# State-space quads: the sum of two state halves and the gate product move from VectorE to GpSimd

**Profile.** How to read it: one execution, slowest core, us unless ns; L and a number is a source line. 1 busy time by engine, 2 the same in 40 slices (tenths; PEclk the granted TensorE clock), 3 DMA queues, 4 the chain that set the end, 5 groups by cost and what they waited for, 6 DMA issues and landing times.

```text
span 1217.1 us, 18894 instructions
## 1 busy us (share of the span) xinstructions
PE 1029.1 (85%) x7000; PEld 619.4 (51%) x7001; DVE 543.2 (45%) x1000; ACT 335.2 (28%) x457; POOL 224.8 (18%) x298
## 2 busy tenths in 40 slices
PE   6899999958999779999980599999999997899900
PEld 1454444325767564444450366666666664566600
DVE  5646786858999952122226121221221221112258
ACT  3616655655444422101120011111111111111133
POOL 2000011221313100113324221111111211012150
PEclk9999999988999889989975699999999999899955
DMA  9722356611231238001016876867717299789474
GB/s 352 275 74 70 122 155 190 167 33 45 51 86 42 57 90 320 27 26 34 18 70 245 309 269 213 304 246 258 250 47 255 58 330 330 265 303 336 143 265 160
DMA packets 100898, 209.68 MB, mean 172 GB/s; under 512 B 7976, under 2 KB 37304, under 8 KB 100480
## 3 DMA queue, kind: packets, MB, share of 16 engines
q1 hardware_dynamic: 83616, 163.33, 38.8%
q0 software_dynamic: 14672, 44.84, 11.8%
q10 hardware_dynamic: 2576, 1.07, 0.5%
HBM read 175.90 MB, written 26.49 MB: 166 GB/s over the span
## 4 chain that ended last, share of the span: by engine, by line
PE 78%; DVE 10%; DMA 5%; issue 3%; ACT 2%; POOL 2%; SPq 0%; POOLq 0%; DVEq 0%; ACTq 0%
PE bank L1565 11%; PE bank L1592 11%; PE bank L1574 11%; PE bank L1527 9%; PE bank L1357 6%; PE bank L1349 6%; PE bank L1329 3%; PE bank L1387 3%; PE bank L1417 3%; PE bank L1481 2%; PE bank L1294 2%; DMA arena<-w 2%; DMA arena<-w_mod 2%; PE bank L1545 2%; PE bank L1517 1%
## 5 line engine op out<-in xcount | busy, mean ns | idle before, releaser
L787 ACT ACT_TABLE_LOAD x40 | 51.3, 1283 | 438.7 <-PE bank L1565 438.7
L1565 PE MATMUL bank<-arena 128*64 128x256 f32 x1280 | 150.4, 389 | 13.0 <-DMA arena<-w 11.1
L1574 PE MATMUL bank<-arena 128*64 128x128 f32 x2560 | 146.6, 273 | 0.0
L1592 PE MATMUL bank<-arena 128*64 128x512 f32 x640 | 146.2, 598 | 0.0
L1574 PEld LDWEIGHTS bank<-arena 128*64 128x64 f32 x2560 | 142.6, 137 | 5.7
L1249 DVE TENSOR_TENSOR arena<-arena,bank 128x128 f32<-128x128 f32 x80 | 23.0, 287 | 255.6 <-ACT arena L787 202.8
L1565 PEld LDWEIGHTS bank<-arena 128*64 128x64 f32 x1280 | 94.0, 141 | 80.3 <-issue 40.2
L1527 PE MATMUL bank<-arena 128*128 128x512 f32 x256 | 115.6, 612 | 1.6 <-issue 1.6
L549 POOL DMA_DIRECT2D arena<-tokens_by_expert x82 | 42.4, 518 | 255.2 <-PE bank L1545 242.3
L1527 PEld LDWEIGHTS bank<-arena 128*128 128x128 f32 x256 | 49.7, 196 | 63.4 <-issue 63.4
L1592 PEld LDWEIGHTS bank<-arena 128*64 128x64 f32 x640 | 42.4, 136 | 75.2 <-issue 75.2
(11 more groups left out here) (289 smaller groups left out, 1412.2 us busy)
## 6 DMA issues: line engine op xcount, KB each, us to landing
arena<-w SPq DMA_DIRECT2D x48, 2048.0 KB, 15.9
arena<-w_mod SPq DMA_DIRECT2D x16, 1024.0 KB
arena<-tokens_by_expert POOLq DMA_DIRECT2D x84, 128.0 KB, 3.1
outputs_by_expert<-arena POOLq DMA_DIRECT2D x80, 128.0 KB, 5.6
arena<-w_mod SPq DMA_DIRECT2D x4, 2048.0 KB, 9.8
arena<-arena SPq DMA_DIRECT2D x16, 288.0 KB, 3.8
arena<-x SPq DMA_DIRECT2D x2, 2048.0 KB, 15.1
arena<-w_in SPq DMA_DIRECT2D x2, 2048.0 KB, 20.8
```

The lines of the kernel that those rows point to most:

```text
L787: A(sl, banks[0][:, 0:2 * HC], ACT.Silu).then_inc(S4["sl_ready"], 1)
L1565: mm = nc.tensor.matmul(banks[0][TT * g:TT * g + TT, 0:2 * HC], x_block(k), ew1[s_][:, k, 2 * HC * g:2 * HC * g + 2 * HC], start=(k == 0), ...
L1574: mm = nc.tensor.matmul(banks[1 + c][TT * g:TT * g + TT, 0:HC], x_block(k), ew3[s_][:, k, f0:f0 + HC], start=(k == 0), stop=(k == KD - 1))
L1592: mm = nc.tensor.matmul(banks[5][TT * h:TT * h + TT, :], hT[:, c, TT * g:TT * g + TT], ew2[s_][:, 2 * g + c, 512 * h:512 * h + 512], start ...
```

**Starting point.**

| what | value |
|---|---|
| median of 3 runs | 1221.57 us (1216.68 to 1222.47) |
| profiled execution | 1218.59 us, its span 1217.1 us |
| busy: TensorE, VectorE, GpSimd | 1029.1, 543.2, 224.8 us |
| L1077, sum of the halves | 8 times, 1847 ns mean |
| L1084, L1085, L1086, the factor | 8 times each, 1358, 1350, 1357 ns mean |
| L1089, scans | 64 times, 468 ns mean |
| L1102, gate product | 8 times, 1060 ns mean |
| L512, L514, phases on GpSimd (128x1280) | 8 times each, 2328, 2319 ns median |
| L531, a float32 sum on GpSimd (128x1024) | 2348 ns median, in a later stage |

**Task.**

```python
def s5_states(u, h0, a_bar, b_bar, reverse):
    bu = jnp.einsum('blgh,gph->blgp', u.astype(jnp.complex64), b_bar)
    a = jnp.broadcast_to(a_bar, (1, u.shape[1]) + a_bar.shape)
    return linear_scan(a, bu, h0, reverse)
...
    y_lat = y_lat + jnp.einsum('blgp,ghp->blgh', h_lat, cmat).real
...
def rglru_mixer(...):
    ...
        h_lat = h_lat + linear_scan(a, b, h0, reverse)
    out_lat = (from_cols(h_lat, rows) * jax.nn.gelu(g_lat.astype(F32))).astype(dtype)
```

**Modification.** The sum of the halves and the gate product leave VectorE's loop. GpSimd does both in `finish(q)`, the sum when all eight banks of the quad are taken, the product right behind it. It calls `finish(q - 1)` after the phases of quad `q`, and the last one after the loop. A new semaphore, `t_ready`, tells VectorE that `t1` holds the sum; it waits for it after the factor and before the scans. The factor's temporary `ct_tmp` lay in the memory of `t2` and now lies in that of `cs`.

```diff
-        bt_tmp, ct_tmp = at(50, 8, CH, GH), at(174.125, 8, CH + 1, GH)
+        bt_tmp, ct_tmp = at(50, 8, CH, GH), at(183.625, 8, CH + 1, GH)
...
+            def finish(q):
+
+                pool.wait_ge(s_taken, 8 * q + 8)
+                g.tensor_tensor(t1, t1, t2, ALU.add).then_inc(t_ready, 1)
+                pool.wait_ge(qj_evac, q + 1)
+                pool.wait_ge(lru_done, NS)
+                m, h = q // 2, q % 2
+                g_ = gq[:, m].rearrange("p (j row cc) -> p j row cc", j=CH, row=ROWS)[:, 4 * h:4 * h + 4]
+                hv = rS[:, m, 0:SEQ].rearrange("p (cc j row) -> p j row cc", cc=8, j=CH)[:, 4 * h:4 * h + 4]
+                g.tensor_tensor(g_, g_, hv, ALU.mult).then_inc(hs_done, 1)
+
             for q in range(NQ):
...
                 g.tensor_tensor(ci, si, quarter.unsqueeze(2).to_broadcast([P, 8, NCH]), ALU.add).then_inc(phase_ready, 1)
+                if q:
+                    finish(q - 1)
+            finish(NQ - 1)
...
-                dve.wait_ge(s_taken, 8 * q + 8)
-                did(v.tensor_tensor(t1, t1, t2, ALU.add))
-
...
                 v.tensor_tensor(ct, ct, ct_tmp, ALU.add).then_inc(ct_ready, 1)
                 dve.wait_ge(ct_ready, q + 1)
+                dve.wait_ge(t_ready, q + 1)
                 for g in range(8):
...
-                dve.wait_ge(qj_evac, q + 1)
-                m, h = q // 2, q % 2
-                g_ = gq[:, m].rearrange("p (j row cc) -> p j row cc", j=CH, row=ROWS)[:, 4 * h:4 * h + 4]
-                hv = rS[:, m, 0:SEQ].rearrange("p (cc j row) -> p j row cc", cc=8, j=CH)[:, 4 * h:4 * h + 4]
-                v.tensor_tensor(g_, g_, hv, ALU.mult).then_inc(hs_done, 1)
```

More of the change, by code:

```diff
@@ L298, in program @@
             "s_ready", "s_taken", "phase_ready", "turn_ready", "pf_ready", "y_ready", "z_ready", "zp_ready", "zT_ready", "diag_ready")
-        qj_ready, qj_evac, hs_done = sems("qj_ready", "qj_evac", "hs_done")
+        qj_ready, qj_evac, hs_done, t_ready = sems("qj_ready", "qj_evac", "hs_done", "t_ready")
         dm_bcb, dm_bcc, dm_cs, dm_toep = sems("dm_bcb", "dm_bcc", "dm_cs", "dm_toep")
```

**Forecast.** The prediction took TensorE's waits for VectorE's read-out factor to set the quads' pace; GpSimd's sum and product, less VectorE's saved sum and some overlap, delay it 2.3 us a quad, about +18 us over eight: 1239.5 us, 1228 to 1251.

**Effect.** The edit cost 1.8% of the run time.

The change made the kernel slower: 1240.75 us median (1237.38 to 1245.9, 4 runs) against 1221.53 us (1216.68 to 1222.47, 4 runs), a ratio of 1.0177 with a 95% interval from 1.0141 to 1.0212. The difference of the medians is 19.2 us. The profiled execution of after was the longest of its four, 1245.9 us, and that of before 1218.59 us, so a subtraction of the two traces shows about 8 us more than the medians do.

The account below looks back on a forecast made before the run.

Parts of the forecast that it names:

- TensorE waits in each quad for the factor, and the sum is ahead of it: State-space quads: TensorE waits for VectorE's read-out factor, 15.1 us over seven quads; the factor starts only after the sum L1077.
- The engines take turns, and the one that waits gets the next turn: On SBUF operands, GpSimd's sum runs after the factor's first operation, its product after the second, both before the last, L1086.
- The way to the other side: Quads' factor: broadcast operands may not collide with GpSimd, or only partly; waits shrink by some 11 us, kernel about 1210 us.
- GpSimd's sum 2.9 us and product 1.2 us: Lengths on GpSimd in each quad: sum of 1280 elements about 2.9 us, product of 512 elements about 1.2 us.
- these were to lose the same 2.3 us as the rest, since its tail stays: Even quads, where a GpSimd phase operation ran into VectorE's sum (2.20 us), lose the same 2.3 us as the others.
- A lower clock of TensorE after longer waits: Upward risk in the quads: longer waits could lower TensorE's granted clock after them; no size given.
- the delay of the factor: Each quad's factor comes 2.9 + 1.2 - 1.5 = 2.6 us later, less overlap 2.3 us; eight quads about +18 us.

**Why the prediction was right, and where it was off.**

The main cause: GpSimd and VectorE take turns on operands read from SBUF, each for a whole instruction. The change put a sum of 2.75 us and a product of 1.4 us on GpSimd just while VectorE builds the read-out factor that TensorE waits for. VectorE was rid of a sum of 1.5 to 2.2 us ahead of the factor, but two of the factor's three operations went from 1.35 us to 4.05 and 2.56 us. What shows it is a pair of runs: GpSimd operations of the same kind and width that nobody needed, added to the kernel before, cost 38.3 us; 4.8 us of GpSimd filling memory in the same places cost nothing (ratio 0.9999, 0.9978 to 1.0021).

Step by step:

- TensorE waits in each quad for the factor, and the sum is ahead of it: right. With the two GpSimd operations shrunk to almost nothing and all signals kept, the quads' stage (from the end of the first quad's factor to the end of the last one's) fell from 145.0 to 132.7 us in one profiled execution, so this chain did set the pace.
- The engines take turns, and the one that waits gets the next turn, so that both GpSimd operations fall ahead of the factor's last operation: right, in this order, in every quad. The forecast read it from one place of the trace before where a GpSimd operation took 3.46 us instead of 2.32 and VectorE's next one 3.33 us instead of 1.21.
- The way to the other side, that the factor's broadcast operands don't collide with GpSimd and the kernel takes about 1210 us: did not come. The factor's second operation, whose two operands are both broadcast, took 4.05 us instead of 1.35 us beside GpSimd's sum.
- GpSimd's sum 2.9 us and product 1.2 us: measured 2.75 and 1.4 us, the sum of the two as forecast.
- In some quads a GpSimd phase operation had lengthened VectorE's sum from 1.49 to 2.20 us, and these were to lose the same 2.3 us as the rest, since its tail stays: this term was mis-sized. They were four, the second, third, fifth and seventh. The quads in which the sum took 1.49 us lost 2.36 us; these four lost 1.65 us, since GpSimd's phases no longer ran into the time after the banks were taken (in six of seven quads of the changed kernel GpSimd is idle for 1.2 to 2.8 us before its sum). The mean is 2.0 us, and TensorE's waits grew by 15.2 us, not 18.
- A lower clock of TensorE after longer waits was named only as a risk: it is a regular term. In the profiled execution the stage's matmuls took 7.9 us more for the same work, at a mean granted clock of 0.90 instead of 0.96. Two profiled executions give one figure, and this one was the longest of four; how much of the 19.2 us between the medians is the clock was not measured. An estimate: 19.2 less the 15.2 us by which the waits grew leaves 4 us.

So the forecast of 1239.5 us came as near to the measured 1240.75 us as it did by luck, nearer than its terms were: 3 us too much for the delay of the factor stood against some 4 us of clock that the sum left out. Of the two moves neither was harmless: with only the sum moved the kernel took 8.8 us longer, with only the product moved 6.5 us. Together they cost 19.2 us, more than 15.4. One reason is that each move by itself already takes away the 0.7 us by which VectorE's sum was longer in four quads, and both together can take it away only once: about 2.8 us.

**What to carry to other kernels.**

Before an elementwise operation goes from VectorE to GpSimd, look at what VectorE does at that moment: if it has two operands in SBUF and GpSimd reads SBUF too, the move puts GpSimd's longer time in the place of VectorE's shorter one on VectorE's chain, even where nobody waits for the result. Better places would be beside operations that read one operand from PSUM, as GpSimd's phases stand in this kernel, or beside VectorE's idle time; moving this work there was not tried. Fills of 4.8 us a quad cost nothing here. Look in the trace before the change for a place where the two engines met: one operation that is longer than its twins by the overlap tells the rule and the price.

**What the runs showed of the hardware.**

- A waiting GpSimd operation gets its turn between two operations that VectorE has queued back to back. In the changed kernel a sum issued at 384.11 us could run only from 385.30, when the factor's first operation ended, and it went ahead of the second, which stands in the trace from 385.22 on. In the kernel with the unneeded work the same sum waited 1.44 us for VectorE's operation instead of 1.19 us and took 4.20 us instead of 3.94: its own part stayed at about 2.75 us.
- In the kernel before, VectorE's 64 multiplications with one operand in PSUM and one in SBUF took 478 to 494 ns each, while GpSimd's phase operations ran beside most of them; those took 2.33 and 2.32 us. These two don't take turns.
- GpSimd's product of 512 elements with a strided operand took 1.4 us of its own and its sum of 1280 contiguous elements 2.75 us: 2.7 ns and 2.15 ns an element. VectorE took 1.06 and 1.49 us for them.
- Two waits of TensorE of nearly the same length, 3.27 and 3.28 us in neighbouring quads, had different ends: after one the clock stayed at 2.4 GHz, after the other the taps ran at about 1.2 GHz and took 3.53 us instead of 2.05. Of the six waits of 3.26 to 3.28 us one only left the clock up for the whole quad. The runs of the changed kernel spread over 8.5 us; whether this is the reason was not measured.
